# Joining runs of small spreads, and key up-projections of two heads as one product, in a hybrid decoder step

**Profiler page.** The page is one execution under the profiler, slowest core; times in us unless marked ns, Lnnn a source line. Parts: engine busy times, 40 slices in busy tenths (PEclk is TensorE's granted clock), DMA queues, the critical chain, the costliest instruction groups (busy, mean ns, idle before and its releaser), DMA issues.

```text
span 1263.3 us, 17981 instructions
## 1 busy us (share of the span) xinstructions
PE 1245.0 (99%) x7078; PEld 1016.0 (80%) x7078; DVE 553.2 (44%) x1395; ACT 246.0 (19%) x632; POOL 153.3 (12%) x210
## 2 busy tenths in 40 slices
PE   7999999999999999999999999999999999999997
PEld 6878777776888888888888787777768888888886
DVE  7966646323235333321178746563231453324212
ACT  3432415320100111110033224242101011111000
POOL 2012442110000000020001034512000000000000
PEclk9999999999999999999999999999999999999999
DMA  9433477677444444464454344785663444444440
GB/s 341 155 99 102 130 256 211 205 197 174 130 141 149 151 149 145 146 215 154 150 155 140 100 120 150 244 242 200 137 186 124 151 141 148 150 151 150 153 136 35
DMA packets 127764, 202.70 MB, mean 160 GB/s; under 512 B 75472, under 2 KB 76528, under 8 KB 124864
## 3 DMA queue, kind: packets, MB, share of 16 engines
q1 hardware_dynamic: 118416, 160.34, 42.4%
q0 software_dynamic: 8768, 40.84, 9.6%
q10 hardware_dynamic: 496, 0.36, 0.1%
HBM read 183.86 MB, written 9.25 MB: 153 GB/s over the span
## 4 chain that ended last, share of the span: by engine, by line
PE 95%; DVE 4%; ACT 1%; issue 0%; DMA 0%; SPq 0%; DVEq 0%; ACTq 0%
PE banks L594 77%; PE banks L1097 1%; PE banks L1095 1%; PE banks L1132 1%; PE banks L989 1%; PE banks L1084 1%; DVE arena L1736 1%; PE banks L738 1%; PE banks L1017 1%; PE banks L696 0%; DMA arena<-in_x 0%; PE banks L1033 0%; DVE arena L2086 0%; PE banks L894 0%; PE banks L611 0%
## 5 line engine op out<-in xcount | busy, mean ns | idle before, releaser
L594 PE MATMUL banks<-arena 128*128 128x264 f32 x4512 | 1032.4, 388 | 6.2 <-DVE arena L1630 5.3
L594 PEld LDWEIGHTS banks<-arena 128*128 128x128 f32 x4512 | 851.2, 190 | 171.3 <-issue 14.1
L1238 ACT ACTIVATE arena<-banks 128x256 f32<-128x256 f32 (+8 forms) x244 | 87.9, 385 | 403.3 <-PE banks L594 293.0
L2247 DVE TENSOR_SCALAR arena<-arena 128x256 f32<-128x256 f32 x44 | 18.2, 414 | 130.3 <-ACT arena L1238 130.0
L2280 DVE SCALAR_TENSOR_TENSOR arena<-banks,arena 128x264 f32<-128x264 f32 x16 | 6.9, 433 | 134.2 <-PE banks L594 134.2
L2461 POOL COPY arena<-arena 128x2 f32<-128x2 f32 x44 | 13.7, 311 | 377.6 <-ACT arena L1238 275.9
L1269 ACT ACTIVATE arena<-banks 128x264 f32<-128x264 f32 x32 | 12.6, 392 | 139.6 <-PE banks L594 139.6
L1825 DVE SCALAR_TENSOR_TENSOR arena<-arena,banks 128x264 f32<-128x264 f32 x16 | 6.9, 430 | 69.2 <-PE banks L594 69.2
L1550 ACT ACTIVATE arena<-arena 128x256 f32<-128x256 f32 x44 | 18.4, 419 | 66.3 <-DVE arena L2249 66.3
L2254 DVE SCALAR_TENSOR_TENSOR arena<-arena 128x256 f32<-128x256 f32 x44 | 18.8, 426 | 26.6 <-ACT arena L1550 26.6
L2259 DVE TENSOR_TENSOR arena<-arena,banks 128x256 f32<-128x256 f32 x42 | 17.7, 422 | 26.3 <-PE banks L594 26.2
(11 more groups left out here) (448 smaller groups left out, 1058.6 us busy)
## 6 DMA issues: line engine op xcount, KB each, us to landing
arena<-in_weights SPq DMA_DIRECT2D x229, 512.0 KB, 3.6
arena<-in_weights SPq DMA_DIRECT2D x113, 256.0 KB, 3.7
arena<-arena SPq DMA_DIRECT2D x128, 64.0 KB, 2.4
arena<-in_s POOLq DMA_DIRECT2D x2, 2048.0 KB, 11.7
out_ss_o<-arena POOLq DMA_DIRECT2D x16, 256.0 KB, 3.1
arena<-in_mla_w POOLq DMA_DIRECT2D x4, 1024.0 KB, 7.1
arena<-in_c POOLq DMA_DIRECT2D x4, 512.0 KB, 5.9
out_sc_o<-arena POOLq DMA_DIRECT2D x16, 128.0 KB, 3.7
```

Of the source, the lines that this page charges most:

```text
L594: mm = nc.tensor.matmul(dst, ring[:, at_:at_ + 128], rhs[:, j, :], start=(start and j == 0), stop=(stop and j == k - 1))
L1238: return A(dst, src, ACT.Copy, scale=scale)
L2247: link(ts(cv, fc[:, j % 3, 0:TP], w[0], par[:, Q_FB + j:Q_FB + j + 1], ALU.mult, ALU.add))
```

**Starting point.**

| what | value |
|---|---|
| median of 3 runs | 1262.67 us (1262.67 to 1263.01) |
| profiled execution, its span | 1263.3 us |
| TensorE busy | 1245.0 us, 99% |
| VectorE busy | 553.2 us, 44% |
| ScalarE busy | 246.0 us, 19% |
| layer 0, first lengths start | 76.63 us |
| layer 0, beta spreads start | 79.27 us |
| layer 0, second lengths start | 81.90 us |
| layer 0, transposes of k start | 82.56 us |
| layer 0, key products start, value products start | 201.94 us, 203.90 us |

**Computes.**

```python
aq = l2norm(aq.reshape(bsz, length, GDN_HEADS, GDN_DK)) * (GDN_DK ** -0.5)
ak = l2norm(ak.reshape(bsz, length, GDN_HEADS, GDN_DK))
beta = jax.nn.sigmoid(a_beta.astype(f32))
...
A = beta[..., :, None] * jnp.einsum('bnhld,bnhmd->bnhlm', k, k) * jnp.where(strict, dec_incl, 0.0)
q_dec = q * jnp.exp(G)[..., None]
...
k_nope = jnp.einsum('bsc,chd->bshd', c_kv, w_uk.reshape(MLA_KV_LORA, MLA_HEADS, MLA_NOPE))
```

**Change tried.** In each of the two layers, the half that stood between the beta spreads and the second four lengths is computed ahead of the beta spreads, so that eight small products follow one another. The half between the decay spreads of heads 1 and 2 is computed after them. The key up-projection of two heads is one product of 128 columns of weights in place of two of 64. The list of the order is changed to match.

```diff
     add("l2"); half(2)
-    add("bcL", 4, "V", 4); half(1); add("bcB", 4, "V"); half(1); add("bcL", 4, "V")
+    add("bcL", 4, "V", 4); half(2); add("bcB", 4, "V"); add("bcL", 4, "V")
     add("kT", 2); add("aq", 8, "V"); half(1)
-    add("vT", 2, "V"); half(2); add("bcE", 2, "V"); half(1); add("bcE", 2, "V", 2); half(6)
+    add("vT", 2, "V"); half(2); add("bcE", 4, "V"); half(7)
...
                 for i in range(4, 8):
                     lengths(i)
-                half(1)
+                half(2)
                 for h in range(NH):
                     spread("bcB", h, R_B)
-                half(1)
                 for i in range(4):
                     lengths(i)
...
                 for h in range(NH):
                     spread("bcE", h, R_EG, P, TT)
-                    if h == 1:
-                        half(1)
-                half(6)
+                half(7)
...
                 for i in range(4):
                     b = claim("uk", i)
-                    for j in range(2):
-                        mm = nc.tensor.matmul(b[64 * j:64 * j + 64, 0:TP], wuk[:, 2 * i + j, :], ckn[:, 0:TP],
-                                              start=True, stop=True, skip_group_check=True)
-                    mm.then_inc(out_ready, 1)
+                    nc.tensor.matmul(b[:, 0:TP], wuk[:, 2 * i:2 * i + 2, :], ckn[:, 0:TP], start=True, stop=True).then_inc(out_ready, 1)
```

**Estimate beforehand.** TensorE, busy 99% of the span, was taken to bound the kernel. +0.7 us in a layer, less 0.2 us for the keys, made +1.0 us over both layers: 1263.6 us, range 1261.4 to 1265.0 us.

**Effect.** Change in run time: +0.24%.

The changed kernel takes 1266.74 us (median of 14 executions, 1263.62 to 1268.86 us) beside 1262.81 us for the kernel before (14 executions, 1262.41 to 1266.11 us). The means are 1266.55 and 1263.46 us. The ratio is 1.0024, 95% interval 1.0015 to 1.0033: slower by about 3.0 us; the medians lie 3.9 us apart. Its executions spread over 5 us, and the longer ones show a lower mean granted TensorE clock: 0.998 at 1263.62 us, 0.995 at 1266.58 us, 0.993 at 1268.86 us.

What follows compares the result with a forecast made beforehand.

Steps and rivals of the forecast that it cites:

- the key products: Key up-projection in each layer: four whole-array products at 1.75 us replace eight half-width ones at 1.96 us, saving 0.2 us.
- the sum: Whole forecast: +0.7 us in a layer, less 0.2 us for the keys, giving +1.0 us over both layers.
- the bank wait of lengths 2 and 3: In the joined run, lengths 2 and 3 wait for VectorE to read beta 0 and 1; transposes start 0.7 us late.
- joining: Beta spreads and second lengths as one run: about 0.3 us saved in a layer, if nothing holds the run up.
- One reading: Four spreads of 264 columns in one group, 79.27 to 79.92 us: about a quarter of whole-array products' time.
- The rival to the slower side: Late scores also miss ScalarE's packing slot, the inverse comes 2 us late: 1266.0 us; chance of slower 0.07.

**Why the prediction was right in its small terms and wrong in the time.**

The forecast was 1263.6 us, no change to speak of, within 1261.4 to 1265.0 us: the joined run was to be held up by VectorE and cost 0.7 us in a layer, the key products to save 0.2 us. Measured were 1266.74 us and a ratio of 1.0024 (1.0015 to 1.0033).

**The main cause is the joined run of four beta spreads and four second lengths.** With one half of whole-array products put back into it, and the other two parts of the change kept, the kernel took 1263.77 us beside 1264.34 us for the kernel before: no loss. With the joined run as the only change it took 1266.85 us, 1.0024 times the time before. The run costs in two ways: about 0.4 us in each layer at full clock, and a lower mean granted clock.

**The first was foreseen.** The half that used to stand between beta and lengths now stands ahead of beta, so VectorE idles 3.03 us there instead of 1.25 us, reads beta and lengths later, and ends the inverse later. The forecast had the transposes 0.7 us late; they were 0.89 us late. It had a layer 0.7 us longer; up to the inverse it was 0.57 us. It gave the key products 0.2 us; the stretch from the inverse to the first scores of the attention came out 0.17 us shorter, 0.05 us of it at the key products themselves (1.91 us from their start to that of the value products, before 1.96 us). It put the sum at +1.0 us for two layers, and the trace at full clock says +0.8 us.

**One reason in it was misplaced.** The forecast put the lateness on the bank wait of lengths 2 and 3. With these two in other banks the transposes started 0.83 us sooner, but TensorE then waited at the scores and at the inverse, and the layer took exactly as long. VectorE's late start decides, so that the 0.7 us for the transposes came near says little for the sum. The forecast also expected 0.3 us from joining, if nothing held the run up: with lengths 2 and 3 in other banks the transposes still started 5.99 us after the first lengths, against 5.93 us with two separate runs. No gain showed, but loads of weights still waited 0.19 us for ScalarE and 0.34 us for VectorE there, so a run that nothing holds up was not measured. One reading was wrong without touching the sum: the four beta spreads, at 0.65 us, took a third and not a quarter of the 1.98 us that four whole-array products of the same width take.

**The step that failed is the one the sum took for granted: that every duration after the change is the one of the trace before, at full clock.** The sum puts a change of the clock at nothing. With the joined run TensorE's mean granted clock is lower. In the profiled execution it fell from 1.00 to 0.50 behind the run of layer 1, and that layer took 1.66 us longer from first lengths to inverse than layer 0. Over 14 executions the clock loss, that is the span times the missing share of the clock, is 6.06 us; for the kernel before it is 3.87 us over 31 executions measured beside the experiments. That is about 2.2 us, and with 0.8 us it makes the 3.0 us measured. This match is good to about 0.8 us only: the kernel before averaged 1264.23 us in those 31 executions and 1263.46 us in the 14 beside the changed kernel, for which no clock is on record. The same sum closes where both kernels were measured together: for the joined run alone 1.76 us and 0.94 us give 2.7 us, where the mean time rose by 2.8 us; with the transposes between beta and lengths 0.74 us and 2.2 us give 2.9 us, where it rose by 3.0 us.

**The rival to the slower side had nearly the right time, 1266.0 us, for a wrong reason.** It had the scores miss ScalarE's packing; VectorE's wait for that is 1.41 us before and after, as these two rows show:

```profile
89.05 1.25 DVE L1847 STREAM_TRANSPOSE arena<-arena 128x1024 f32<-128x1024 f32 x1 [1.41 <-ACT arena L1238]
88.75 1.25 DVE L1841 STREAM_TRANSPOSE arena<-arena 128x1024 f32<-128x1024 f32 x1 [1.41 <-ACT arena L1232]
```

**What stays open** is what in the run of eight lowers the clock, and where all of the extra falls stand. Moving lengths 2 and 3 to other banks left 5.29 us of clock loss, putting the transposes inside the run 6.08 us, doing them as ordinary products 6.08 us; one half behind the run and only one ahead of it raised the loss to 8.12 us. Only the half inside the run brought it to 3.79 us.

A fall right behind the run was seen in two traces, in one layer each, out of six traces with the run, that is two of twelve passes. The other falls in these traces stand ahead of the page scores, in eight of twelve passes, and the two traces without the run have them there too, in two of four. So part of the extra loss may fall there. Not all of it can: at a mean clock of 0.994 an execution loses 7.6 us, of which 2.5 us lie at the end, and at 1.7 us for a fall the rest is about three falls, while an execution passes the page scores only twice. Of 45 executions of the five kernels that have the run together with the other two parts of the change, 12 are at 0.994 or less; of 51 executions without the run, none is. The one of the 12 that has a trace, with ordinary products for the transposes, shows one of its three falls behind the run. With the joined run as the only change none of 10 executions was that low; their mean clock loss is 4.81 us, and why it is smaller was not tried.

**What to carry to other kernels.**

Before joining small products into one run, ask what the work between them was hiding: here it let VectorE start on beta 1.8 us earlier (3.45 us after the first lengths instead of 5.23 us), and with it in place the clock loss was no higher than in the kernel before (3.79 us beside 3.87 us). Here a merge meant to save some tenths of a microsecond came with more falls of the clock, at 1.7 us for each, so compare the mean granted clock of many executions and not the busy share. And when a wait is removed ahead of another engine's result, look whether it comes back at the next one.

**What the runs showed of the hardware.**

The clock fell while TensorE counted as busy: 1.00, 0.79 and 1.00 of each microsecond from 703 to 706 us, ahead of the fall behind the run in the changed kernel, with the longest idle time shown at 0.21 us. In both traces with a fall behind the run it fell 2 to 3 us after the run of eight began, during or just ahead of the transposes. A busy share of 0.79 to 1.00 does not tell how much of the array works: the eight spreads use two or four of its 128 rows (forms 2*128 and 4*128). That the few rows are what lowered the clock is not shown.

The kernel before has a fall too, elsewhere: in its profiled execution behind 2.2 us without products, ahead of the page scores. These windows show it:

```profile
928.00:928.50 0.50, 0.00 (x0) 1.00 1.12 369
...
930.50:931.00 0.50, 0.50 (x5) 0.68 0.93 275
931.00:931.50 0.50, 0.50 (x2) 0.50 0.84 238
```

None of the 31 executions of it measured beside the experiments had a mean clock below 0.995, while 4 of 14 of the changed kernel did.

The Trainium skill (TensorE: Matmul & The Clock Gate, A second HAM failure mode: psum-queue depth-cycling) describes a kernel whose short waits between groups of products, as it goes round its PSUM banks, make the clock go up and down. Here the removal of TensorE's idle time in the run did not bring the clock loss down to where it was: 5.29 us were still lost, beside 3.87 us in the kernel before.
